# Linear attention in a hybrid layer: 128-row products grouped ahead of 64-row ones, and the norm factor spread by two single-pass products

## The edit

The first 128-row products of all four heads now stand ahead of all 64-row ones, and only the first of each PSUM bank carries the start flag. The diagonal matrix is written twice, as a high and a low `F32R` part, and the spreading product becomes two `F32R` products that accumulate. The high and low parts leave `R` for buffers of their own, and an `F32R` copy of the ones is made once.

```diff
+        ginvhi = at("gla_inverse_hi", [P, 4], F32R, late + 800)
+        ginvlo = at("gla_inverse_lo", [P, 4], F32R, late + 832)
+        ones_r = at("ones_r", [P, P], F32R, late - 1024)
...
-        gdiag = R[:, 0:HALF].rearrange("p (h n) -> p h n", h=4)
+        gdhi = at("gla_diag_hi", [P, 4, P], F32R, WRING + 6 * wbytes)
+        gdlo = at("gla_diag_lo", [P, 4, P], F32R, TMP + 12 * S)
...
                         pe.matmul(bank[2][:, q, m * P:(m + 1) * P], gvt[b % 2][:, h * P:(h + 1) * P],
-                                  gst[b % 2][:, q, m, :], start=True, stop=False, skip_group_check=True)
+                                  gst[b % 2][:, q, m, :], start=(m == 0), stop=False, skip_group_check=True)
+                for m in range(2):
                     for c in range(2):
...
-                pe.matmul(ps(1), ones[:, :], R[:, 0:HALF], start=True, stop=True).then_inc(s_gla_spread, 1)
+                pe.matmul(ps(1), ones_r[:, :], gdhi[:, :, :].rearrange("p h n -> p (h n)"), start=True, stop=False)
+                pe.matmul(ps(1), ones_r[:, :], gdlo[:, :, :].rearrange("p h n -> p (h n)"), start=False, stop=True)\
+                    .then_inc(s_gla_spread, 1)
...
                 order.link(dve.reciprocal(ginv[:, :], groot[:, :]))
+                order.link(dve.tensor_copy(ginvhi[:, :], ginv[:, :]))
+                order.link(dve.tensor_tensor(ginvlo[:, :], ginv[:, :], ginvhi[:, :].bitcast(F32), ALU.subtract))
                 if b:
                     dve.wait_ge(s_gla_spread, b)
-                dve.tensor_tensor(gdiag, ident[:, :].rearrange("p (a n) -> p a n", a=1).broadcast_to([P, 4, P]),
-                                  ginv[:, :].rearrange("p (h a) -> p h a", a=1).broadcast_to([P, 4, P]), ALU.mult)\
-                    .then_inc(s_gla_diag, 1)
+                eye = ident[:, :].rearrange("p (a n) -> p a n", a=1).broadcast_to([P, 4, P])
+                dve.tensor_tensor(gdhi[:, :, :], eye, ginvhi[:, :].bitcast(F32).rearrange("p (h a) -> p h a", a=1)
+                                  .broadcast_to([P, 4, P]), ALU.mult)
+                dve.tensor_tensor(gdlo[:, :, :], eye, ginvlo[:, :].rearrange("p (h a) -> p h a", a=1)
+                                  .broadcast_to([P, 4, P]), ALU.mult).then_inc(s_gla_diag, 1)
...
             gla_state(0)
+            dve.tensor_copy(ones_r[:, :], ones[:, :])
```

More of the change, by code:

```diff
@@ L181, in hybrid_then_mixer_kernel @@
         ginv = at("gla_inverse", [P, 4], F32, late + 768)
+        ginvhi = at("gla_inverse_hi", [P, 4], F32R, late + 800)
+        ginvlo = at("gla_inverse_lo", [P, 4], F32, late + 832)
+        ones_r = at("ones_r", [P, P], F32R, late - 1024)
         TMP = top[0]
```

## The computation

```python
def gla_chunked(q, k, v, log_g):
    ...
    q_dec = q * jnp.exp(G)
    k_dec = k * jnp.exp(-G)
    scores = jnp.where(causal, jnp.einsum('bhnid,bhnjd->bhnij', q_dec, k_dec), 0.0)
    o_intra = jnp.einsum('bhnij,bhnje->bhnie', scores, v)
    ...
    o_inter = jnp.einsum('bhnid,bhnde->bhnie', q_dec, prev_states)
    return (o_intra + o_inter).reshape(b, h, s, dv)

    # in hybrid_mixer: o / sqrt(mean(o*o) + eps) * weight, per head and token
    o = rms_norm_2(o, gla_norm_w)...
    gla_out = o * jax.nn.silu(r)
    return jnp.concatenate([pool_out, gla_out], axis=-1) @ w_out
```

## Where the time went without the edit

| what | value |
|---|---|
| time, median of 3 | 2601.72 us (lowest 2600.72) |
| profiled execution | 2600.78 us, span 2599.2 us |
| TensorE busy, whole span | 2527.5 us, 97% |
| VectorE / ScalarE busy, whole span | 54% / 29% |
| TensorE on the chain that ended last | 92% |
| stretch 1434 to 1503 us (six blocks): TensorE idle | none |
| the same stretch: VectorE busy | 54 to 62% |
| granted clock, 1414 to 1422 us | 0.54 |
| granted clock, 1434 to 1513 us | 1.00 |
| start to start of two single-pass 512-column products | 0.23 us |
| ScalarE `go` copy (L1396) done, then `gla_sum` (L924) begins, one block | 1469.89, 1473.41 us |

### Profiler output for the unedited kernel

The page is one execution under the profiler, slowest core; times in us unless marked ns, Lnnn a source line. Parts: engine busy times, 40 slices in busy tenths (PEclk is TensorE's granted clock), DMA queues, the critical chain, the costliest instruction groups (busy, mean ns, idle before and its releaser), DMA issues.

```text
span 2599.2 us, 32675 instructions
## 1 busy us (share of the span) xinstructions
PE 2527.5 (97%) x11995; PEld 2084.1 (80%) x11995; DVE 1392.2 (54%) x2212; ACT 746.8 (29%) x1407; POOL 102.0 (4%) x100
## 2 busy tenths in 40 slices
PE   6999999999999999999999999989999999999997
PEld 5868888888788878878787888888888888888886
DVE  6435666666552233344564554383487437743763
ACT  4223333343441121132042242262322112211223
POOL 4000000000000000012000020001100000000000
PEclk8999999999999999999999999999999999999998
DMA  5111111111111131131110012301111111111112
GB/s 172 49 32 33 57 40 48 40 40 43 49 47 47 48 113 48 48 105 45 49 49 25 25 57 74 113 25 33 41 56 49 49 49 48 47 50 44 47 52 77
DMA packets 233535, 140.72 MB, mean 54 GB/s; under 512 B 4510, under 2 KB 228915, under 8 KB 232450
## 3 DMA queue, kind: packets, MB, share of 16 engines
q1 hardware_dynamic: 230386, 125.37, 16.3%
q0 software_dynamic: 3088, 14.54, 1.6%
HBM read 127.30 MB, written 12.58 MB: 54 GB/s over the span
## 4 chain that ended last, share of the span: by engine, by line
PE 92%; DVE 4%; ACT 1%; DMA 1%; issue 1%; SPq 0%; DVEq 0%; ACTq 0%
PE bank L686 26%; PE bank L688 26%; PE bank L687 26%; PE bank L777 1%; PE bank L942 1%; PE bank L943 1%; PE bank L944 1%; PE bank L765 1%; PE bank L738 1%; DMA wraw<-in_xattn_wkv_dram 1%; DVE wlo L1585 1%; PE bank L766 1%; PE bank L767 1%; PE bank L789 1%; PE bank L791 1%
## 5 line engine op out<-in xcount | busy, mean ns | idle before, releaser
L686 PE MATMUL bank<-xhi,whi 128*128 128x512 f32 x1088 | 426.1, 392 | 9.6 <-DVE xt L1616 8.4
L687 PE MATMUL bank<-xlo,whi 128*128 128x512 f32 x1088 | 424.8, 390 | 0.0
L688 PE MATMUL bank<-xhi,wlo 128*128 128x512 f32 x1088 | 424.7, 390 | 0.0
L1585 DVE TENSOR_TENSOR wlo<-wraw,whi 128x1024 fp32r<-128x1024 f32 (+1 forms) x225 | 269.0, 1196 | 131.2 <-ACT whi L1148 74.5
L1148 ACT ACTIVATE whi<-wraw 128x1024 fp32r<-128x1024 f32 x150 | 158.4, 1056 | 623.6 <-PE bank L688 623.2
L686 PE MATMUL bank<-x4hi,whi 128*128 128x512 f32 x704 | 274.6, 390 | 0.0
L688 PE MATMUL bank<-x4hi,wlo 128*128 128x512 f32 x704 | 274.2, 390 | 0.0
L687 PE MATMUL bank<-x4lo,whi 128*128 128x512 f32 x704 | 274.2, 389 | 0.0
L686 PEld LDWEIGHTS bank<-xhi,whi 128*128 128x128 f32 x1088 | 205.0, 188 | 53.8 <-DVE xt L1616 8.8
L687 PEld LDWEIGHTS bank<-xlo,whi 128*128 128x128 f32 x1088 | 205.0, 188 | 42.8 <-issue 0.2
L688 PEld LDWEIGHTS bank<-xhi,wlo 128*128 128x128 f32 x1088 | 204.9, 188 | 42.6
(11 more groups left out here) (347 smaller groups left out, 4548.1 us busy)
## 6 DMA issues: line engine op xcount, KB each, us to landing
wraw<-in_w_in_dram SPq DMA_DIRECT2D x85, 512.0 KB, 3.9
wraw<-in_ffn_w_up_dram SPq DMA_DIRECT2D x44, 512.0 KB, 3.8
wraw<-in_xattn_wkv_dram SPq DMA_DIRECT2D x16, 512.0 KB, 3.9
wraw<-in_ffn_w_down_dram SPq DMA_DIRECT2D x16, 512.0 KB, 3.6
xraw<-in_x_dram SPq DMA_DIRECT2D x4, 1024.0 KB, 7.3
x_spill<-xt SPq DMA_DIRECT2D x8, 512.0 KB, 6.4
conv_spill<-tv POOLq DMA_DIRECT2D x8, 512.0 KB, 3.2
wraw<-in_w_attn_out_dram SPq DMA_DIRECT2D x8, 512.0 KB, 3.8
```

The source lines that it names most:

```text
L686: pe.matmul(acc, whi[slot][:, k, :], xh, start=(k == 0), stop=False)
L687: pe.matmul(acc, whi[slot][:, k, :], xl, start=False, stop=False)
L688: last = pe.matmul(acc, wlo[slot][:, k, :], xh, start=False, stop=(k == k_tiles - 1))
L1585: dve.tensor_tensor(wlo[slot][:, 0:n, :], wraw[slot][:, 0:n, :], whi[slot][:, 0:n, :].bitcast(F32), ALU.subtract).then_inc(s_wlo, 1)
```

## A guess before measuring

TensorE was taken to bound the stretch, never idle over six of eight blocks. Savings of 2.4 and 1.7 us less 0.8 us made 3.3 us, from 2601.7 to 2598.3 us, range 2595.0 to 2601.0 us.

## Measured

Run time stayed within half a per cent, down by 0.26%.

| | before | with the change |
|---|---|---|
| median of 17 executions each | 2600.91 us | 2594.29 us |
| profiled execution | 2600.78 us | 2593.28 us |
| its span, mean granted clock | 2599.2 us, 0.988 | 2591.7 us, 0.989 |
| ratio, 95% interval | | 0.9974 [0.9964, 0.9983] |

The account below looks back on a forecast made before the run.

Parts of the forecast that it names:

- the spread: In each block, two single-pass products take 0.46 us instead of 0.86; six in the full stretch save 2.4 us.
- the grouping: In the attention output, one pair of row-count switches fewer saves 0.2 us a block, 1.7 us over eight.
- TensorE bounds the stretch, VectorE's work is hidden: Over six of eight blocks TensorE is never idle; VectorE, busy little more than half, does its added work free.
- The tail: Behind the last block VectorE's longer diagonal step costs 1.2 us, less 0.4 us given back: 0.8 us.
- The way to a slower kernel: In all eight blocks, VectorE's added 1.2 us delays ScalarE's copies of the squares, a microsecond's wait each, ending near 2609 us.

## Review

### Why the prediction was wrong

The forecast was 2598.3 us, from a sum of 2.4 us for the spread, 1.7 us for the grouping and 0.8 us lost at the end, with a range of 2595.0 to 2601.0 us; 2594.29 us were measured. The mechanism was right. Two steps failed: the term for the grouping was too small (0.2 us a block for 0.35), and the range was laid around three executions of a kernel whose time moves with the granted clock. The second put the time outside: with the grouping at its measured size the forecast would have been about 2597 us, still inside.

**The main cause.** The change makes the kernel about 4 us faster because TensorE, never idle in the attention's full blocks, has 0.73 us less to do in each: 0.39 us because the norm factor is spread by two single-pass products instead of one plain `F32` product, and 0.34 us because TensorE changes between 128-row and 64-row products once instead of twice. The block's period fell from 11.39 to 10.66 us. With the spread alone it was 11.00 us, with the grouping alone 11.05 us. The whole stage is 3.7 us shorter in the trace (102.60 to 98.89 us, with a granted clock of 0.77 in its first 22 us in both), and at equal granted clock the kernel is 4.1 us faster (0.5 either way, over 43 executions of the kernel before and 28 with the change).

**TensorE bounds the stretch, VectorE's work is hidden.** Right. With only VectorE's three added instructions in the kernel before, the period stayed at 11.39 us.

**The spread: two single-pass products at 0.46 us instead of 0.86, 0.4 us a block.** The sum is right, 0.39 us, with some luck in its parts: the pair took 0.55 us and not 0.46, and it began 0.08 us sooner behind the transposes.

**The tail: VectorE's longer step costs 0.8 us net.** About right. VectorE's added work alone costs 1.0 us once, behind the last block; with the spread alone, from the seventh sum over partitions to the first product of the second gated half, the net is 0.55 us (16.00 to 16.55). The spread as a whole was predicted at 2.4 - 0.8 = 1.6 us and measured 1.9 us at equal clock (0.6 either way).

**The grouping: an estimate of 0.2 us a block.** This term was mis-sized. It was guessed from the two groups' 1.23 us, with no row that showed the same products without a switch. The pair of switches cost 0.35 us: the same products took 2.27 us alternating and 1.92 us grouped. The trace before would have given it: records follow each other 0.11 us apart, so two 128-row products (four records) should take 0.44 us and took 0.64, and four 64-row products, whose records run in pairs, should take 0.44 us and took 0.59; that is 0.20 + 0.15 = 0.35 us. With the grouping alone the stage fell by 2.6 us, where 1.7 was forecast, and the kernel by 3.3 us at equal clock (0.6 either way). In the change itself about 0.3 us of it is lost at the end, where TensorE, being early, waits 0.4 us for ScalarE's copy. The Trainium skill, in "TensorEngine Tiling (Array Packing)", section "Key Properties", states that changing the tiling mode drains TensorE. The traces fit that, with 0.35 us lost at the pair of changes between 128 and 64 rows. With the alternation doubled the period rose by 1.55 us. The changes of row count cost the same there (a single 128-row product took 0.42 us, again 0.20 more than its two records), which makes 0.70 us; the rest comes from the order of the 64-row products, which that kernel also turned: neighbours no longer lay in different halves of the rows and different PSUM banks, and their records started one after the other instead of in pairs, so that two products took the 0.59 us in which four ran before.

**The level and the width of the range.** This is what put the measured 2594.29 us outside 2595.0 to 2601.0. I subtracted 3.3 us from a median of three executions, 2601.7 (which makes 2598.4, not 2598.3), and allowed some 3 us around it. At equal clock the kernel before took 2601.0 us where the granted clock was 0.987 and 2597.2 us where it was 0.989; the 17 executions with the change had 0.9893 on average, so the level that I started from was some 4 us too high for them. The same kernel before took 2593.9 to 2604.1 us over 43 executions, with granted clocks of 0.986 to 0.991, and 0.001 of clock goes with 1.7 us. Its median was 2600.91 us in one comparison and 2596.47 us in another; the change was 6.6 us faster by the medians of the first and 0.6 us by those of the second. In the first comparison's two traces, 3.8 of 7.5 us lie outside the changed stage, where TensorE's instructions are the same. The clock fell or didn't behind the same waits: a kernel with TensorE's program as before showed a granted clock of 1.00 from 1414 to 1436 us, where the kernel before showed 0.77 (1.00 is 2.4 GHz throughout, and below it a part of the time runs at 1.2 GHz). The Trainium skill, in "TensorE: Matmul & The Clock Gate", section "What's actually happening", calls the number of matmuls at the low clock, at the start of a kernel, run-variable for one and the same kernel; here the granted clock varied from execution to execution in the middle of the kernel as well. That the change raises the clock by itself isn't supported: its mean clock was 0.9893 in the first comparison and 0.9883 in the second, where the kernel before had 0.9896.

**The way to a slower kernel**, a microsecond's wait in every block, by VectorE's work delaying ScalarE's copies, didn't come. In one block of the kernel before, ScalarE's copy was done at 1469.89 us and the product that waits for it began at 1473.63 us (the 1473.41 us that I had noted is the dense product ahead of it), a slack of 3.7 us. With the change it was 2.0 us, and only in the last block did TensorE wait for the copy, 0.4 us.

### What to carry to other kernels

On a TensorE that is never idle, read a product's cost from one start to the next, group small products by row count, and count each change of row count: a pair of them cost 0.35 us here, in long groups and in short ones. Keep 64-row products of different row halves and different PSUM banks next to each other, as their records then start in pairs; when an experiment reorders them, check that the pairs are still there. Work moved to a half-idle engine is free in the steady blocks and is paid once, where the pipeline drains; a trace shows both stretches separately. When a change is worth less than half a per cent, take its size from the stage in two traces or from executions at equal granted clock, and take the range from the scatter of many executions of the kernel before, not from three.

### What the hardware showed that was not expected

- Four 64-row products that alternated between the two halves of the rows and between two PSUM banks took 0.59 us to the next 128-row product; two in the same half and the same bank took the same 0.59 us. Records of the first kind started two to a step of 0.11 us, of the second one to a step. Whether the half or the bank decides wasn't separated.
- With the alternation doubled, in its one profile, the granted clock from 1446 to 1484 us was 0.91, where the kernel before had 1.00, though TensorE's records covered all 38 us in both. Whether the alternation lowers the clock or that was one execution's chance stays open; it was run once. The two windows, of the kernel with the alternation doubled and of the kernel before (columns: window, its length, busy time and instructions of PE, PEld, DVE, ACT and POOL, granted clock, DMA share, GB/s):

```profile
1446.00:1484.00 38.00, 38.00 (x241) 30.66 (x240) 18.57 (x36) 8.10 (x17) 0.00 (x0) 0.91 0.07 22
```

```profile
1446.00:1484.00 38.00, 38.00 (x283) 31.20 (x282) 23.09 (x46) 10.87 (x24) 0.00 (x0) 1.00 0.08 22
```

- The granted clock of one and the same kernel ranged from 0.986 to 0.991 between executions, which by the 1.7 us for 0.001 moved its time by some 8 us, more than the change is worth.
